# A hybrid decoder layer: the 24 last rows as one tile, its value and output projections over four column groups

**Profiler page.** One profiled execution on the slowest core, in us unless ns is written; L12 is line 12 of the kernel. 1 busy time (PEld: TensorE's weight loads), 2 busy tenths in 40 slices (PEclk: granted clock), 3 DMA queues, 4 the chain that ended last, 5 costly groups with the idle time before them and its releaser, 6 DMA issues.

```text
span 1582.8 us, 17359 instructions
## 1 busy us (share of the span) xinstructions
PE 1424.2 (90%) x6556; PEld 660.1 (42%) x6556; DVE 545.0 (34%) x1096; ACT 166.5 (11%) x366; POOL 154.3 (10%) x131
## 2 busy tenths in 40 slices
PE   5999597889997995999999999899899899999897
PEld 5656476875452644333333332233232232233232
DVE  2137845833233224232332322322323222222233
ACT  1133122112101000000000000000000000000000
POOL 1024444500012000000000000000000000000000
PEclk7999798985568995999999999999999999999999
DMA  7534563010038827869999999999999999999997
GB/s 232 184 121 160 174 242 132 8 47 1 0 114 265 316 99 309 362 263 429 429 429 428 428 429 428 429 429 428 429 429 429 429 428 429 429 427 429 429 428 293
DMA packets 72777, 487.61 MB, mean 308 GB/s; under 512 B 11039, under 2 KB 15647, under 8 KB 48158
## 3 DMA queue, kind: packets, MB, share of 16 engines
q1 hardware_dynamic: 57430, 449.81, 69.1%
q10 hardware_dynamic: 10032, 20.02, 3.6%
q0 software_dynamic: 5280, 17.31, 3.1%
HBM read 481.24 MB, written 5.97 MB: 308 GB/s over the span
## 4 chain that ended last, share of the span: by engine, by line
DMA 40%; PE 20%; DVE 1%; issue 0%; ACT 0%; DVEq 0%; POOLq 0%; ACTq 0%
DMA wu<-in_w_up 40%; PE bank L1655 16%; PE bank L1665 1%; DMA xg<-h_dram,idx 1%; PE bank L1646 1%; PE bank L1671 0%; PE bank L1705 0%; PE bank L1687 0%; PE bank L1637 0%; DVE u L1808 0%; DVE u L1805 0%; DVE xr L1765 0%; DVE oh L1746 0%; ACT ysb L1735 0%; DVEq L1571 0%
## 5 line engine op out<-in xcount | busy, mean ns | idle before, releaser
L1655 PE MATMUL bank<-wu,xT 128*64 128x512 f32 x992 | 225.0, 598 | 47.2 <-DMA wu<-in_w_up 47.2
L1655 PE MATMUL bank<-wd,hT 128*64 128x512 f32 x1024 | 228.5, 599 | 0.0
L1655 PE MATMUL bank<-wg,xT 128*64 128x512 f32 x992 | 222.1, 601 | 0.0
L478 PE MATMUL bank<-hT,wg 128*128 128x280 f32 x640 | 161.2, 412 | 0.1
L1655 PEld LDWEIGHTS bank<-wu,xT 128*64 128x64 f32 x992 | 66.3, 136 | 203.7 <-issue 115.2
L478 PEld LDWEIGHTS bank<-hT,wg 128*128 128x128 f32 x640 | 125.2, 197 | 34.6 <-issue 3.5
L1765 DVE TENSOR_TENSOR xr<-xr,bank 128x512 f32<-128x512 f32 (+1 forms) x198 | 126.3, 679 | 28.2 <-PE bank L1665 24.6
L1655 PEld LDWEIGHTS bank<-wd,hT 128*64 128x64 f32 x1024 | 71.1, 137 | 155.2 <-issue 122.4
L1655 PEld LDWEIGHTS bank<-wg,xT 128*64 128x64 f32 x992 | 67.9, 138 | 151.2 <-issue 136.9
L1614 POOL DMA_INDIRECT xg<-h_dram,idx x33 | 31.5, 956 | 903.0 <-DVE idx L1754 903.0
L1665 PE MATMUL bank<-ysb,comb 64*128 64x512 f32 (+1 forms) x384 | 112.0, 627 | 0.8 <-ACT ysb L1735 0.8
(11 more groups left out here) (411 smaller groups left out, 1338.1 us busy)
## 6 DMA issues: line engine op xcount, KB each, us to landing
wd<-in_w_down SPq DMA_DIRECT2D x64, 2048.0 KB, 25.7
wu<-in_w_up SPq DMA_DIRECT2D x62, 2048.0 KB, 26.2
wg<-in_w_gate SPq DMA_DIRECT2D x62, 2048.0 KB, 24.6
wg<-in_w_in ACTq DMA_DIRECT2D x9, 2048.0 KB, 9.1
wd<-in_cache_k SPq DMA_DIRECT2D x64, 256.0 KB, 3.3
wd<-in_cache_v SPq DMA_DIRECT2D x32, 256.0 KB, 4.5
wd<-in_cache_v POOLq DMA_DIRECT2D x32, 256.0 KB, 3.8
wg<-in_w_in SPq DMA_DIRECT2D x2, 2048.0 KB, 10.3
```

What stands on the lines that cost most here:

```text
L478: last = mm(ps(b, P, T), w[:, k, P * c:P * c + P], hT[:, k], start=k == 0, stop=k == 7)
L1655: last = mm(bank[b][64 * a:64 * a + 64, :], x[:, k % 4, 64 * (k // 4):64 * (k // 4) + 64], W[buf][:, k, 512 * a:512 * a + 512], start=name ...
```

**Old kernel.**

| | us |
|---|---|
| median of 3 runs | 1584.95 |
| lowest, highest | 1578.16, 1585.98 |
| the profiled execution's own time | 1584.38 |
| its span in the profile | 1582.8 |
| TensorE busy (matmul) | 1424.2 |
| VectorE busy | 545.0 |
| ScalarE busy | 166.5 |
| GpSimd busy | 154.3 |

**Task.**

```python
h = _rmsnorm(x, g_mix)                       # 272 prompt rows, 8 sample rows, 1024 wide
(qkv_a, z_a, b_a, a_a, q_f, k_f, v_f, f_f, gate_a, gate_f) = _split_cols(
    jnp.einsum('btd,de->bte', h, w_in))      # v_f: 512 columns
...
vf = v_f.astype(f32).reshape(B, T, H_F, HD_F)          # also an output
...
mixed = jax.nn.sigmoid(gate_a) * (o_a @ p_a) + jax.nn.sigmoid(gate_f) * (o_f @ p_f)
x = x + mixed @ w_o                          # 1024 x 1024
y = _moe(_rmsnorm(x, g_ffn).reshape(B * T, D_MODEL), w_router, b_router,
         w_gate, b_gate, w_up, b_up, w_down, b_down)   # top 4 of 32 experts
x = x + y.reshape(B, T, D_MODEL)
```

**Patch.** The last tile becomes 24 rows that lie side by side on partitions 0 to 23 (16 prompt rows, then 8 sample rows); the zeroing of that tile ahead of its loads is gone, and so is the separate tile of sample values. In the value and the output projection the tile's 24 rows are the stationary operand in four column groups of the array, each group with a quarter of the weight's columns (128 of 512, 256 of 1024), and each writes to partitions 32a to 32a + 23 of one bank. The copies and additions behind them are four pieces of a quarter of the width. Everything that ran over 40 rows or 296 columns runs over 24 or 280.

```diff
-ROWS = [(0, 0, 0, P), (1, 0, P, P), (2, 0, 2 * P, 16), (2, 32, NP, NS)]
+NLAST = T - 2 * P
+COUNT = [P, P, NLAST]
+ROWS = [(0, 0, P), (1, P, P), (2, 2 * P, 16), (3, NP, NS)]
...
-            sp.wait_ge(S["x2_zeroed"], 1)
             sp.dma_start(xr[0:16, 2, :], i["x_prompt"][0, 2 * P - NMETA:, :]).then_inc(S["x2_in"], 16)
-            sp.dma_start(xr[32:32 + NS, 2, :], i["x_sample"].rearrange("b t d -> (b t) d")).then_inc(S["x2_in"], 16)
+            sp.dma_start(xr[16:16 + NS, 2, :], i["x_sample"].rearrange("b t d -> (b t) d")).then_inc(S["x2_in"], 16)
...
-            nc.gpsimd.memset(xr[:, 2, :], 0.0).then_inc(S["x2_zeroed"], 1)
...
             def put_v2(b):
-                nc.scalar.activation(vD[:, :], bank[b][32:32 + NS, :], ACT.Copy)
-                return nc.scalar.activation(vr[0:16, 2], ps(b, 16, 512), ACT.Copy)
+                for a in range(4):
+                    ins = nc.scalar.activation(vr[0:NLAST, 2, P * a:P * a + P], bank[b][32 * a:32 * a + NLAST, 0:P], ACT.Copy)
+                return ins
...
             for k in range(KT):
-                for _, p0, c0, n in ROWS[2:]:
-                    last = mm(bank[b][p0:p0 + n, :], hT[:, k, c0:c0 + n], w[:, k], start=k == 0, stop=k == 7)
+                for a in range(4):
+                    last = mm(bank[b][32 * a:32 * a + NLAST, 0:P], hT[:, k, 2 * P:T], w[:, k, P * a:P * a + P],
+                              start=k == 0, stop=k == 7)
...
             for t in range(3):
-                for half in range(2):
-                    b = 4 + (2 * t + half) % 4
-                    if t == 2:
-                        pe.wait_ge(S["x_mid"], 1)
+                if t < 2:
+                    for half in range(2):
+                        for k in range(KT):
+                            last = mm(bank[4 + 2 * t + half][:, :], mixT[:, k, P * t:P * t + P], wd[:, k, 512 * half:512 * half + 512],
+                                      start=k == 0, stop=k == KT - 1)
+                else:
+                    pe.wait_ge(S["x_mid"], 1)
                     for k in range(KT):
-                        w = wd[:, k, 512 * half:512 * half + 512]
-                        for _, p0, c0, n in (ROWS[t:t + 1] if t < 2 else ROWS[2:]):
-                            last = mm(bank[b][p0:p0 + n, :], mixT[:, k, c0:c0 + n], w, start=k == 0, stop=k == KT - 1)
+                        for a in range(4):
+                            last = mm(bank[4][32 * a:32 * a + NLAST, 0:256], mixT[:, k, 2 * P:T], wd[:, k, 256 * a:256 * a + 256],
+                                      start=k == 0, stop=k == KT - 1)
...
-                for half in range(2):
-                    b = 4 + (2 * t + half) % 4
-                    c = slice(512 * half, 512 * half + 512)
-                    for _, p0, c0, n in (ROWS[t:t + 1] if t < 2 else ROWS[2:]):
-                        last = tt(xr[p0:p0 + n, t, c], xr[p0:p0 + n, t, c], bank[b][p0:p0 + n, :], ALU.add)
+                if t < 2:
+                    for half in range(2):
+                        c = slice(512 * half, 512 * half + 512)
+                        last = tt(xr[:, t, c], xr[:, t, c], bank[4 + 2 * t + half][:, :], ALU.add)
+                else:
+                    for a in range(4):
+                        c = slice(256 * a, 256 * a + 256)
+                        last = tt(xr[0:NLAST, 2, c], xr[0:NLAST, 2, c], bank[4][32 * a:32 * a + NLAST, 0:256], ALU.add)
...
-    ROWS_T = [P, P, 40]
-    NROW = 2 * P + 40
...
-                    last = mm(bank[banks[a]][0:ROWS_T[t], :], comb[q, P * t:P * t + ROWS_T[t]], ysb[q, :], start=True, stop=True)
+                    last = mm(bank[banks[a]][0:COUNT[t], :], comb[q, P * t:P * t + COUNT[t]], ysb[q, :], start=True, stop=True)
```

More of the change, by code:

```diff
@@ L114, in ps @@
         return a
-    h_dram = nc.dram_tensor("h_dram", [2 * P + 40, D], F32).ap()
+    h_dram = nc.dram_tensor("h_dram", [T, D], F32).ap()
     wg = sb("wg", [P, KT, D])
@@ L147, in build @@
     vr = sb("vr", [P, 3, 512], c=mix)
-    vD = sb("vD", [NS, 512], c=mix)
     kD = sb("kD", [NS, 512], c=mix)
@@ L267, in _ @@
                     key_pages(b2, s)
-            for t, _, c0, n in ROWS[:3]:
+            for t, c0, n in ROWS[:3]:
                 sp.wait_ge(S["sm_done"], 1)
@@ L322, in _ @@
                 act.wait_ge(S[f"x{t}_in"], 16 if t == 1 else 32)
-                n = P if t < 2 else 40
+                n = COUNT[t]
                 me.link(nc.scalar.activation(hr[0:n, t], xr[0:n, t], ACT.Square, accum_out=ss[0:n, t:t + 1]))
@@ L375, in put_v2 @@
             def put_v2(b):
-                nc.scalar.activation(vD[:, :], bank[b][32:32 + NS, :], ACT.Copy)
-                return nc.scalar.activation(vr[0:16, 2], ps(b, 16, 512), ACT.Copy)
+                for a in range(4):
+                    ins = nc.scalar.activation(vr[0:NLAST, 2, P * a:P * a + P], bank[b][32 * a:32 * a + NLAST, 0:P], ACT.Copy)
+                return ins
             proj("v2", put_v2)
             weights(4)
-            for t, _, c0, n in ROWS[:3]:
+            for t, c0, n in ROWS[:3]:
                 store(o["v_prompt"][0, 0, c0:c0 + n], vr[0:n, t], "proj", f"v{t}")
-            store(o["v_sample"][0, :, 0], vD[:, :], "proj", "v2")
+            store(o["v_sample"][0, :, 0], vr[16:NLAST, 2], "proj", "v2")
             def before(tile):
@@ L396, in before @@
                     t = tile - 8
-                    _, _, c0, n = ROWS[t]
+                    _, c0, n = ROWS[t]
                     misc(f"krow{t}", copy(kro[t], n, 512))
@@ L451, in _ @@
             b = bank_of("v", "small")
-            for t, (_, _, c0, n) in enumerate(ROWS):
+            for t, c0, n in ROWS:
                 for k in range(KT):
@@ L531, in before @@
                     t = tile - 8
-                    rows_of(f"krow{t}", lambda c, c0, n: qk[:, 4 + c, c0:c0 + n], ROWS[t][2], ROWS[t][3])
+                    rows_of(f"krow{t}", lambda c, c0, n: qk[:, 4 + c, c0:c0 + n], ROWS[t][1], ROWS[t][2])
                 elif tile == 11:
@@ L577, in _ @@
             src = ps(4, P, KT, 64)
-            tt(hT[:, :, 256:272], src[:, :, 0:16], spread(gmix[:, :], 2, 16), ALU.mult)
-            tt(hT[:, :, 272:280], src[:, :, 32:40], spread(gmix[:, :], 2, NS), ALU.mult).then_inc(S["hT_done"], 1)
+            tt(hT[:, :, 2 * P:T], src[:, :, 0:NLAST], spread(gmix[:, :], 2, NLAST), ALU.mult).then_inc(S["hT_done"], 1)
             full_wait(dve, "v", "small")
@@ L585, in _ @@
             b = bank_of("v", "small")
-            for t, (_, _, _, n) in enumerate(ROWS):
+            for t, _, n in ROWS:
                 ins = tt(smz[0:n, t], bank[b][0:n, 16 * t:16 * t + 16], bias16[0:n, :], ALU.add)
@@ L1050, in _ @@
             for c in range(4):
-                last = tr(bank[4][:, 8 * c:8 * c + 8], vD[:, P * c:P * c + P], ident[0:NS, 0:NS])
+                last = tr(bank[4][:, NLAST * c:NLAST * c + NLAST], vr[0:NLAST, 2, P * c:P * c + P], ident[0:NLAST, 0:NLAST])
             last.then_inc(S["vT_full"], 1)
@@ L1225, in _ @@
             dve.wait_ge(S["vT_full"], 1)
-            me.link(cp(vT[:, :, :].rearrange("p c b -> p (c b)"), bank[4][:, 0:32]))
+            me.link(cp(vT[:, :, :], ps(4, P, 4, NLAST)[:, :, 16:NLAST]))
             def put_stage(b):
@@ L1299, in build @@
     S.renew()
-    TILE = [P, P, 40]
-    COLS = [(0, P), (P, P), (2 * P, 40)]
+    COLS = [(0, P), (P, P), (2 * P, NLAST)]
     blk3 = ctx.enter_context(ExitStack())
@@ L1325, in build @@
     h2r = sg[:, :, :].rearrange("p a b -> p (a b)")[:, 0:3 * D].rearrange("p (t n) -> p t n", t=3)
-    h2T = co[:, :, :].rearrange("p a b -> p (a b)")[:, 0:KT * 296].rearrange("p (k c) -> p k c", k=KT)
+    h2T = co[:, :, :].rearrange("p a b -> p (a b)")[:, 0:KT * T].rearrange("p (k c) -> p k c", k=KT)
     W = {"gate": wg, "up": wu, "down": wd}
@@ L1354, in _ @@
                 sp.wait_ge(S["h2_rows"], t + 1)
-                sp.dma_start(h_dram[P * t:P * t + TILE[t], :], h2r[0:TILE[t], t]).then_inc(S["h2_stored"], 16)
+                sp.dma_start(h_dram[P * t:P * t + COUNT[t], :], h2r[0:COUNT[t], t]).then_inc(S["h2_stored"], 16)
             load_matrix(sp, "down", 0)
@@ L1368, in _ @@
             for t in range(3):
-                n = TILE[t]
+                n = COUNT[t]
                 act.wait_ge(S["x_mid"], t + 1)
@@ L1482, in _ @@
             me.link(nc.vector.memset(valid[:, :], 0.0))
-            me.step(nc.vector.memset(valid[0:16, :], 1.0))
-            me.step(nc.vector.memset(valid[32:40, :], 1.0))
+            me.step(nc.vector.memset(valid[0:NLAST, :], 1.0))
             me.step(nc.vector.memset(lg[:, :, :], 0.0))
@@ L1546, in build @@
     lcol = sb("lcol", [P, 2], c=blk4)
-    rowf = sb("rowf", [P, NROW], c=blk4)
-    comb = sb("comb", [P, NROW], c=blk4)
+    rowf = sb("rowf", [P, T], c=blk4)
+    comb = sb("comb", [P, T], c=blk4)
     xg = sb("xg", [P, 512], c=blk4)
@@ L1562, in build @@
     bdn = sb("bdn", [NEXP, D], c=blk4)
-    weT = sb("weT", [NEXP, NROW], c=blk4)
-    rowi = sig[:, :].bitcast(I32)[:, 0:NROW]
```

(12 more changed lines are left out.)

**Estimate beforehand.** The expert loop, paced by its weight stream, sets the end; the change can only start it earlier. 1585 - 10 (third block) - 2 (first block) = 1573 us, range 1566 to 1581.

**Effect.** The kernel now needs 0.86% less time.

The changed kernel takes 1568.17 us (median of 5 runs, 1567.09 to 1573.48) where the kernel before took 1584.56 us beside it (5 runs, 1578.16 to 1585.98). The ratio is 0.9914, 95% interval 0.9897 to 0.9931: 13.6 us gained, 10.9 to 16.3. The profiled execution took 1568.17 us, its span is 1566.6 us.

A forecast was written before the change was run, and what follows sets the result against it.

The forecast's parts named there:

- That four groups overlap, and no weight load holds them back: Third block, last tile's output projection: about 3.5 us instead of 13.91 if all four overlap, perhaps 6 to 7 if held back.
- The strongest way to the other side: Both projections stay as long (no overlap beyond two, or weight loads and drains): 1584 us; within 0.5% given 0.25.
- That the last addition would start at once and be shorter: Third block: addition begins at 581.3 to 585, takes about 1.5 us, ends at 583 to 586.5; 8 to 11.5 us gained.
- the first block: its term: Value projection saves 2 to 5 us, but VectorE and the key products limit the block later, so 2 us counted.

The follow-up runs named there:

- the variants: Changed kernel with output projection group by group (1574.95 us), with value projection group by group (1571.42 us), or with one column group in both projections (1585.42 us).
- one variant: Changed kernel with only the last tile's output projection issued group by group instead of the four groups in turn; 1574.95 us, ratio 0.9956 to the kernel before.

**Why the prediction was right, and where its sum was off.**

The main cause of the gain is that the four column groups of TensorE run side by side when neighbouring matmuls lie in different groups. The last tile's output projection fell from 13.91 to 3.65 us and its value projection from 7.04 to 1.95 us, and nearly all of both lies on the path to the expert loop, which the weight stream then paces as before.

**That four groups overlap, and no weight load holds them back, was right.** The forecast for the output projection was 3.5 us if all four overlap (an eighth of tile 0's 27.73 us), up to 7 if issuing or weight loads hold them back. It measured 3.65 us. The proof that it is the overlap: with the same 64 records issued group by group, neighbours sharing a group, the projection took 11.47 us and the kernel 1574.95 us, against 1564.13 us for the changed kernel on the same chip. That difference of 10.8 us has run scatter in it (1571 to 1579 us); the trace shows 7.8 us of it. With all 24 rows in one group it took 13.91 us, and the kernel 1585.42 us against 1582.81 us before the change. The compact tile by itself gains nothing that shows in the time, and narrower matmuls one behind the other gain only the 2.4 us that overlap at the changes of group. The Trainium skill, "TensorE: Matmul & The Clock Gate", "Why this matters for your kernels", gives 2.38 times for three column tiles of 32 with 512 columns; with four groups this case has 13.91 / 3.65 = 3.8, and no run here has three.

The strongest way to the other side had been that each group pays its weight load of about 91 ns and a drain. The loads of the changed kernel are 103 ns each, 64 of them, and they ran beside the matmuls: in the timeline of the changed kernel 64 loads take 3.17 us of the 3.65.

```profile
574.79 3.17 PEld L1420 LDWEIGHTS bank<-wd,mixT 128*24 128x24 f32 x64 [0.17 <-issue]
574.80 3.65 PE L1420 MATMUL bank<-wd,mixT 128*24 128x256 f32 x64
```

Were they paid one after the other, 64 x 0.103 = 6.6 us of loads alone would not fit. The Trainium skill, "TensorEngine Tiling (Array Packing)", "Key Properties", states that different tiles can do weight loads and matmuls in parallel; the trace agrees, with 3.17 us for those 6.6 us of loads.

**That the last addition would start at once and be shorter was right.** It was to take 1.5 us and to gain 8 to 11.5 us with the projection, likely 10. It took 1.70 us instead of 2.75. From the start of tile 0's product to the end of that addition the third block went from 45.25 to 33.96 us: 11.3 us, at the upper end. VectorE finished tile 1 at 578.39 us and TensorE the projection at 578.45, so the addition, at 578.52, followed both at once, and a still faster projection would gain next to nothing more there.

**The step that failed is the first block: its term was put at 2 us and is 5.5.** The prediction let VectorE and the key products swallow more than half of what the value projection saved. The projection saved 5.1 us, and from its start to the second block it went from 174.98 to 169.47 us, 5.5 us; with the compact tile but one column group it stayed at 174.91 us. With the value projection alone slowed from 1.95 to 5.93 us by its order, that stretch grew from 168.16 us (a second profile of the changed kernel) to 172.02 us, by 3.86 us for 3.98. VectorE is busy in that block, but it is not free to run ahead: its convolution had waited up to 10.8 us for ScalarE's copies of the projections that stand behind the value projection on TensorE, and still waits 10.8 us after the change. ScalarE is no bound there either, for these copies wait for TensorE, 38.0 us before and 37.7 after. A wait that keeps its length while its releaser moves means that the whole chain moved. The error was to read a busy engine as a bound, where its wait, followed back through the copy, leads to TensorE.

**Why the time still came out close: in part by luck.** The loop was forecast 12 us earlier; it began 15.2 us earlier in the profile: 5.6 + 11.3 + 1.1 us in the router, less 2.7 us in the second block. The medians differ by 16.4 us; by the ratio it is 13.6 us, 10.9 to 16.3. The 3.5 us missing in the first block's term and the 2.7 us lost in the second block nearly cancelled. In the later runs beside the variants, the changed kernel took 1564.13 us against 1582.81, 18.7 us less; the forecast range began at 1566 us, so the sum as a whole was put too low. The 2.7 us lost and the 1.1 us won are not tied to the split by any profile: the second block took 294 us in the kernel before and in one variant, 296 to 297 us in the other four profiles, one of which has no split and starts that block as late as the kernel before; the router took 18.12 us in a second profile of the changed kernel, as before the change. The kernel before and the first profile of the changed one differ in the granted clock of one stretch. Three windows of the cache's value products in the second block, in the kernel before and in the changed one, each from 16.2 to 28.2 us behind the start of these products (columns as in the windows of 800 us):

```profile
470.00:474.00 4.00, 2.66 (x8) 0.68 (x8) 0.00 (x0) 0.00 (x0) 1.61 (x3) 0.72 1.01 364
474.00:478.00 4.00, 4.00 (x12) 1.35 (x12) 1.32 (x3) 0.00 (x0) 0.00 (x0) 0.86 0.92 334
478.00:482.00 4.00, 4.00 (x16) 1.24 (x12) 2.35 (x11) 0.00 (x0) 1.07 (x2) 1.00 0.74 209
```

```profile
462.65:466.65 4.00, 2.25 (x8) 0.57 (x8) 0.00 (x0) 0.00 (x0) 1.61 (x3) 0.83 0.99 336
466.65:470.65 4.00, 4.00 (x6) 1.16 (x4) 0.19 (x2) 0.00 (x0) 0.00 (x0) 0.50 0.97 355
470.65:474.65 4.00, 4.00 (x11) 1.25 (x12) 3.28 (x9) 0.00 (x0) 0.00 (x0) 0.50 0.68 215
```

In the first window TensorE is idle for part of the time in both, at the end of a wait for pages of the cache (3.47 and 3.42 us). Behind it the kernel before is granted 0.86 and then 1.00; the changed kernel stands at 0.50, which is 1.2 GHz, in both windows, and issues 17 records where the other has 28. This stretch is not the whole of the 2.7 us. Here is the second block as one window, in the kernel before, in the changed one and in the second profile of the changed one:

```profile
255.01:549.16 294.15, 258.32 (x1246) 169.86 (x1246) 121.23 (x314) 43.66 (x126) 45.10 (x61) 0.74 0.32 111
```

```profile
249.40:546.26 296.86, 259.57 (x1246) 169.25 (x1246) 120.67 (x314) 43.72 (x126) 45.09 (x61) 0.74 0.32 110
```

```profile
246.83:543.25 296.42, 257.28 (x1246) 169.60 (x1246) 120.49 (x314) 43.66 (x126) 45.07 (x61) 0.75 0.32 110
```

The mean clock is 0.74, 0.74 and 0.75. TensorE is busy 1.3 us longer in the second window than in the first, and 1.0 us less than there in the third; it is idle for 35.8, 37.3 and 39.1 us: both long ones have more idle time than the short one, and neither has a lower mean clock. What makes the one execution longer than the other stays open.

**What to carry to other kernels.**

A product with few rows on the stationary side should be split over the column groups of the array, with the groups in the inner loop: 24 rows by 1024 columns took 13.91 us in one group, 11.47 us in four groups issued one after the other, and 3.65 us in four groups in turn. Making such a tile compact without the split gained nothing that shows in the time (1585.42 us against 1582.81). To judge whether a saving passes through a block, follow the next consumer's wait back, engine by engine, to where it starts (here from VectorE through ScalarE's copy to TensorE), and do not go by which engine is busy.

**What was not expected of the hardware.**

Even when issued group by group, matmuls of the next group start before the old group is done: the starts in a group lie 0.216 us apart for 256 columns, but at each change of group four records of the new group start beside the last four of the old, 0.006 to 0.024 us from them. That made the projection 11.47 us instead of the 13.9 of a strict sequence, and 5.93 instead of 6.9 us for 128 columns. The second surprise is the second block: the same order of work came out at 294 or at 296 to 297 us, and no profile ties that to the split. Two traces laid side by side differ by a stretch at a clock of 0.50 in one and 0.86 to 1.00 in the other, but the mean clock of the whole block is 0.74 in both, so that the cause is not shown.
